# Matrix inversion, GLA gates and key products moved among the attention heads of a two-layer hybrid trunk

## The chip, the cores and the metric

One core of one Trainium2 chip runs the whole program. The metric is the device time of one execution in microseconds (us), the median of three runs. TensorE (PE), VectorE (DVE), ScalarE (ACT), GpSimd (POOL) and the DMA queues of SyncE work in parallel, each through its own list of instructions in order, and meet at semaphores.

## The reference

Two decoder layers on 256 tokens of width 1024, all float32. Each layer projects the normalised input once and splits the columns among three mixers: RWKV-7 (4 heads of 64), attention (6 heads of 64) and gated linear attention, GLA (6 heads of 64).

```python
def step(state, inp):                      # RWKV-7, per token
    r_t, w_t, k_t, v_t, a_t, b_t = inp
    sa = jnp.einsum('bhvk,bhk->bhv', state, a_t)
    state = (state * w_t[:, :, None, :] + sa[..., None] * b_t[:, :, None, :]
             + v_t[..., None] * k_t[:, :, None, :])
    return state, jnp.einsum('bhvk,bhk->bhv', state, r_t)
...
lg = jax.nn.log_sigmoid(gd @ gate_up + gate_b) / GLA_GATE_TAU      # GLA, chunks of 64
b = jnp.cumsum(lg, axis=2)
q_in, k_in = q * jnp.exp(b), k * jnp.exp(-b)
att = jnp.where(causal, jnp.einsum('bnihk,bnjhk->bnhij', q_in, k_in), 0.0)
state_next = state * decay_n[..., None] + kv_n
```

The three results are joined, projected by `w_out` and added to the input; then comes a SwiGLU mixer, dense in layer 0 and top 2 of 8 experts in layer 1, and at the end one more norm.

## The kernel before

Everything stays in SBUF with channels on the partitions. A layer runs 17 projection units (`project(l, u)`, L498) into two PSUM banks in turn; ScalarE takes each out (`take`) and, behind some, rounds the next weight tiles to their high part (`round_tile`, L1306), whose rest VectorE computes (`split_tiles`, L1738). Units 12 to 16 are run between the attention heads. For a head, `scores` (L736) makes the product of queries and keys, VectorE scales it and finds the maximum (`soft_max`, L1859), ScalarE takes the exponential (`exponentials`, L1422), VectorE divides (`soft_scale`, L1873), `turn_probs` (L753) transposes, ScalarE copies (`take_head`, L1436) and `attend` (L763) multiplies with the values.

RWKV-7 is computed in chunks of 64 tokens. `rwkv_products` (L574) transposes the four operands of the scan, `pairwise` (L595) forms products of 64x64 blocks, and the unit lower triangular blocks are inverted by doubling: `level0`, then five levels of `invert_product` (L618) and `invert_update` (L634). Each level goes TensorE, ScalarE (`take_product`, L1468), TensorE, VectorE (`update_inverse`, L1921), with a mask of GpSimd beside (L468). The solves (`rwkv_solve_nv`, `rwkv_solve_c`) follow, and `rwkv_scan` (L682) goes through the four chunks with an output block of `w_out` (`out_block`, L845) behind each.

GLA has its gates (`gla_gates`, L777: a matmul, then Abs, Relu, Exp and Ln on ScalarE, a difference and a running sum on VectorE, two Exp on ScalarE), token-major keys (`gla_token_major`), `gla_pairwise`, four steps of state (`gla_scan`, L807, each waiting for VectorE's `gla_state`, L1941), `gla_inside` and `gla_norm` (L839).

Before the change the inversion begins behind the last head, and GLA's steps stand between its levels. The order is written out by hand, separately for each engine. Where TensorE would wait, `hold` (L484) issues matmuls on constants whose result is not read. The weights come in slots of a ring by DMA, each asked for when an earlier slot is used up.

Of the kernel before, what the change touches and what calls it, by code (L numbers as in the profile page):

```python
# [160 lines left out]
def build_trunk(nc, xT, pos, con, par, lora, small, v1, router, w_in, w_out, w_ffn, w_moe, out):  # L161
    with ExitStack() as ctx:
# [59 lines left out]

        tw = part(T)
        sw, aa, gg, At, kk, Kt, Bt, bonus, wt = (part(RP * T, RP) for _ in range(9))
        u_low = rounded("u_low", "lent", [P, KB, T], lent_at[0])
        tokm = part(4 * NT * 256, 4, NT)
# [5 lines left out]
        MT, X, ML, Y, T1 = (mats[:, i, 0:512].rearrange("p (a b c) -> p a b c", a=2, b=4) for i in range(5))  # L232
# [6 lines left out]
        nv, c0, uu = tmpA, tmpB, kk  # L239
# [11 lines left out]
        ktok = av  # L251
        gst = sb("gst", [P, GP, P])
        gtmp = sb("gtmp", [P, GP, P])
# [220 lines left out]
        def _(pe):  # L474
# [99 lines left out]
            def rwkv_products(l):  # L574

                pe.wait_ge(S("score_taken"), 6 * l + 6)
                for q, src in enumerate((At, Bt, Kt, ym)):
# [28 lines left out]
            def level0(l):  # L606
                for g in range(2):
                    if g:
                        hold(4)
                    pe.wait_ge(S("y0_ready"), 2 * l + g + 1)  # L610
                    pe.wait_ge(S("tok_taken"), 4 * l + 4)
                    for m in range(4):
                        for r in rows_of:
                            last = mm(bank[4 + g][r, m * CH:(m + 1) * CH], T1[r, g, m, :], C("eye", CH)[r, :],
                                      start=True, stop=True)
                    last.then_inc(S("m0_done"), 1)

            def invert_product(l, lev):  # L618

                for g in range(2):  # L620
                    i = l * 10 + (lev - 1) * 2 + g
                    pe.wait_ge(S("level_part"), i + 1)
                    if lev == 1:
                        pe.wait_ge(S("x0_ready"), 2 * l + g + 1)
                    else:
                        pe.wait_ge(S("x_updated"), l * 8 + (lev - 2) * 2 + g + 1)
# [7 lines left out]
            def invert_update(l, lev):  # L634
                for g in range(2):
                    i = l * 10 + (lev - 1) * 2 + g
                    pe.wait_ge(S("t1_taken"), i + 1)
                    if lev < 5:
                        for m in range(4):
                            for r in rows_of:  # L640
                                last = mm(bank[4 + g][r, m * CH:(m + 1) * CH], Y[r, g, m, :], T1[r, g, m, :],
                                          start=True, stop=True)
                        last.then_inc(S("xd_done"), 1)
# [6 lines left out]
            def rwkv_solve_nv(l):  # L650

                pe.wait_ge(S("pair_taken"), l * 8 + 4)
                for g in range(2):
                    for m, (t, p) in enumerate(hm):
                        c = p * P + g * HD
                        for r in rows_of:
                            last = mm(bank[4][r, t * T + c:t * T + c + HD], MT[r, g, m, :], tokm[r, 3, t, c:c + HD],
                                      start=True, stop=True)
                last.then_inc(S("nv_done"), 1)
                for q, r in enumerate(rows_of):  # L660
                    for g in range(2):
                        for m, (t, p) in enumerate(hm):
                            c = p * P + g * HD
                            at = p * T + t * P + q * CH
                            last = mm(bank[5][g * HD:(g + 1) * HD, at:at + CH], tokm[r, 0, t, c:c + HD], Y[r, g, m, :],
# [16 lines left out]
            def rwkv_scan(l):  # L682
# [4 lines left out]
                for n in range(NCH):  # L687
# [11 lines left out]
                    if n < NCH - 1:  # L699
                        for p in range(RP):  # L700
                            cc = slice(p * P, (p + 1) * P)
                            mm(bank[4][:, cc], tokm[rows, 1, t, cc], uu[rows, t, cc], start=True, stop=False)
                            last = mm(bank[4][:, cc], tokm[rows, 2, t, cc], tokm[rows, 3, t, cc], start=False, stop=True)
# [3 lines left out]
                for q, r in enumerate(rows_of):  # L707
                    for g in range(2):
                        for m, (t, p) in enumerate(hm):
# [4 lines left out]
                            last = mm(o, tokm[r, 3, t, c:c + HD], X[r, g, m, :], start=False, stop=True,  # L714
# [21 lines left out]
            def scores(l, h):  # L736
# [8 lines left out]
                else:  # L745
                    pe.wait_ge(S("score_taken"), i - 1)
                for t in range(NT):
                    n = (t + 1) * P
                    last = mm(bank[4 + g][:, t * P:t * P + n], aqk[r, p, t * P:(t + 1) * P], aqk[r, 3 + p, 0:n],
# [27 lines left out]
            def gla_gates(l):  # L777
                pe.wait_ge(S("proj_taken"), l * NU + NU)
                for p in range(GP):
                    b = bank[p // 2]  # L780
# [26 lines left out]
            def gla_scan(l, n):  # L807
# [4 lines left out]
                elif n < 3:  # L812
                    hold(n + 2, 1, T)
# [348 lines left out]
            for l in range(2):  # L1162
# [26 lines left out]

                scores(l, 0)  # L1190
                scores(l, 1)
                for h in range(5):
                    project(l, 12 + h)
                    turn_probs(l, h)
                    if h < 4:
                        scores(l, h + 2)
                    else:
# [12 lines left out]

                invert_product(l, 1)
                invert_update(l, 1)
                hold(4)
# [1107 lines left out]
```

## Time and profile before

| What | Value |
|---|---|
| Time, median of three runs | 1639.97 us (1639.36 to 1640.21) |
| Profiled execution: its own time, its span | 1639.91 us, 1638.1 us |
| TensorE busy | 1618.7 us, 99% |
| VectorE, ScalarE, GpSimd busy | 1250.5, 1020.6, 20.9 us |
| Layer 0, first `scores` to first matmul of `rwkv_scan` | 83.95 to 169.59 us |
| The same in layer 1 | 484.91 to 570.43 us |

The span is from the first to the last instruction, and the time holds 1.8 us around it. Most of the span is the mixers behind (dense and experts); the two stretches in the last rows are where the change lies. A busy share counts every matmul, those of `hold` too.

### The profile page before, as it was taken

The numbers are of one execution on the slowest core, as the hardware profiler recorded it, in microseconds if no ns is written. First come the engines' busy times: TensorE is split into PE (matmuls) and PEld (weight loads), VectorE is DVE, ScalarE is ACT, GpSimd is POOL, SyncE is SP. The second block draws the span as 40 slices with busy tenths as digits, with TensorE's granted clock in tenths as the row PEclk, the third lists the DMA queues.
The fourth block names the chain that finished last, engine by engine and source line by source line (L and its number), as shares of the span: only waits on it lengthen the run. The fifth ranks groups of instructions, "written<-read, shape, count | busy, mean of one in ns | idle before, by whom it ended". The sixth has DMA issues, their size and how long they took to land.

```text
span 1638.1 us, 31718 instructions
## 1 busy us (share of the span) xinstructions
PE 1618.7 (99%) x12998; PEld 1463.6 (89%) x12998; DVE 1250.5 (76%) x1795; ACT 1020.6 (62%) x1606; POOL 20.9 (1%) x24
## 2 busy tenths in 40 slices
PE   9999999999999999999999999999999999999997
PEld 9779899999977888899998998999989999989986
DVE  6735565555673558989889989889989979998996
ACT  5533344434444336777777777678778677777775
POOL 0002000000000100000000000000000000000000
PEclk9999999999999999999999999999999999999999
DMA  7430134455342026999999999999999999999992
GB/s 277 155 131 14 52 142 175 176 188 200 124 155 103 3 94 254 369 372 356 355 333 356 352 365 358 354 331 363 359 364 362 354 332 362 350 362 360 353 361 90
DMA packets 41207, 430.65 MB, mean 263 GB/s; under 512 B 4960, under 2 KB 5216, under 8 KB 6384
## 3 DMA queue, kind: packets, MB, share of 16 engines
q1 hardware_dynamic: 41072, 428.73, 70.1%
q8 instruction: 100, 1.64, 0.4%
q14 instruction: 35, 0.29, 0.0%
HBM read 427.66 MB, written 1.05 MB: 262 GB/s over the span
## 4 chain that ended last, share of the span: by engine, by line
PE 95%; DVE 3%; DMA 1%; ACT 1%; SPq 0%; issue 0%; DVEq 0%; ACTq 0%
PE bank L1083 39%; PE bank L1097 19%; PE bank L935 7%; PE bank L521 5%; PE bank L962 4%; PE bank L510 3%; PE bank L865 2%; PE bank L487 1%; PE bank L1152 1%; DMA rts<-in_router 1%; PE bank L1134 1%; PE bank L873 1%; PE bank L1063 1%; PE bank L544 1%; PE bank L481 1%; PE bank L630 1%
## 5 line engine op out<-in xcount | busy, mean ns | idle before, releaser
L1083 PE MATMUL bank<-w_high,x_low 128*96 128x256 f32 x1792 | 502.1, 280 | 0.0
L1083 PE MATMUL bank<-w_high,x_high 128*96 128x256 f32 x1792 | 501.2, 280 | 0.5 <-ACT x_high L1620 0.5
L2197 DVE TENSOR_TENSOR ring_low<-ring,w_high 128x1024 fp32r<-128x1024 f32 x256 | 301.3, 1218 | 26.1 <-ACT w_high L1595 25.2
L1083 PEld LDWEIGHTS bank<-w_high,x_high 128*96 128x96 f32 x1792 | 290.4, 162 | 16.3 <-issue 0.6
L1083 PEld LDWEIGHTS bank<-w_high,x_low 128*96 128x96 f32 x1792 | 290.1, 162 | 0.0
L1083 PE MATMUL bank<-ring_low,x_high 128*96 128x256 f32 x1024 | 287.7, 281 | 0.0
L1595 ACT ACTIVATE w_high<-ring 128x1024 fp32r<-128x1024 f32 x256 | 256.2, 1054 | 0.0
L2197 DVE TENSOR_TENSOR lent_low<-lent,w_high 128x1024 fp32r<-128x1024 f32 x192 | 225.6, 1215 | 9.1 <-ACT w_high L1595 9.1
L1083 PE MATMUL bank<-lent_low,x_high 128*96 128x256 f32 x768 | 215.7, 281 | 0.0
L1595 ACT ACTIVATE w_high<-lent 128x1024 fp32r<-128x1024 f32 x192 | 192.4, 1056 | 0.0
L1083 PEld LDWEIGHTS bank<-ring_low,x_high 128*96 128x96 f32 x1024 | 165.7, 162 | 8.7
L1670 ACT ACTIVATE hcol<-bank 128x96 fp32r<-128x96 f32 x224 | 55.6, 248 | 185.5 <-PE bank L1152 185.5
L1097 PE MATMUL bank<-down_odd_high,hcol 128*96 128x512 f32 x448 | 164.6, 408 | 1.2 <-DVE hcol L2235 1.2
L1097 PE MATMUL bank<-down_even_high,hcol 128*96 128x512 f32 x448 | 164.5, 408 | 0.0
L1083 PEld LDWEIGHTS bank<-lent_low,x_high 128*96 128x96 f32 x768 | 124.2, 162 | 6.7
L935 PE MATMUL bank<-u_parts,f_high 128*128 128x256 f32 x704 | 127.8, 283 | 0.8 <-DVE ring_low L2054 0.4
L935 PEld LDWEIGHTS bank<-u_parts,f_high 128*128 128x128 f32 x704 | 109.8, 192 | 1.1 <-DVE ring_low L2054 0.6
L1097 PE MATMUL bank<-ring_low,hcol 128*96 128x512 f32 x256 | 100.9, 394 | 0.0
L935 PE MATMUL bank<-u_parts,ring_low 128*128 128x256 f32 x352 | 99.6, 283 | 0.0
L1097 PEld LDWEIGHTS bank<-down_odd_high,hcol 128*96 128x96 f32 x448 | 72.7, 162 | 24.9 <-DVE lent_low L2232 1.6
L2232 DVE TENSOR_TENSOR ring_low<-ring,down_even_high 128x1024 fp32r<-128x1024 f32 x64 | 77.9, 1217 | 21.6 <-ACT down_even_high L1668 21.6
L1097 PEld LDWEIGHTS bank<-down_even_high,hcol 128*96 128x96 f32 x448 | 72.4, 162 | 23.3
(348 smaller groups left out, 3124.5 us busy)
## 6 DMA issues: line engine op xcount, KB each, us to landing
ring<-in_moe SPq DMA_DIRECT2D x128, 1536.0 KB, 8.5
lent<-in_moe SPq DMA_DIRECT2D x96, 1536.0 KB, 8.7
ring<-in_ffn SPq DMA_DIRECT2D x22, 1536.0 KB, 6.4
ring<-in_w_in SPq DMA_DIRECT2D x17, 1536.0 KB, 6.1
ring<-in_w_out SPq DMA_DIRECT2D x4, 1536.0 KB, 6.2
ring<-in_w_out SPq DMA_DIRECT2D x2, 1024.0 KB, 4.9
ring<-in_w_in SPq DMA_DIRECT2D x2, 768.0 KB, 7.1
ring<-in_w_in SPq DMA_DIRECT2D x2, 576.0 KB, 4.0
```

The source lines that it names most:

```text
L481: last = mm(norm_bank(n)[:, 0:T], ones, uT[:, k, :], start=(k == 0), stop=(k == KB - 1))
L510: last = mm(b[:, 0:AW], uT[:, k, t * P:(t + 1) * P], w[:, k, :], start=(k == 0), stop=(k == KB - 1))
L521: last = mm(b[:, i2 * T:(i2 + 1) * T], w[x][:, k, :], (u_high, u_low)[y][:, k, :], start=(k + x + y == 0), stop=(k == KB - 1 and x == 1))
L865: last = mm(bank[OUT_BANKS[m // 2]][:, (m % 2) * T:(m % 2 + 1) * T], w[x], (mix_high, mix_low)[y][:, OUT_ORDER[i], :], start=(i == 0 and m ...
L935: last = mm(bank[4 + c % 2][:, m * T:(m + 1) * T], w[x], u_parts[:, y, k, :], start=(start and x + y == 0), stop=(k == KB - 1 and x == 1), ...
L962: last = mm(bank[m // 2][:, (m % 2) * T:(m % 2 + 1) * T], w[x][:, m * P:(m + 1) * P], h_parts[:, c % 2, y, :], start=(first and m % 2 + x ...
L1083: last = mm(bank[4 + par][0:CAP, 0:2 * P], x_parts[e // 2 % 2][x][:, 4 * q + k, e % 2, :], w[y], start=(q + k + x + y == 0), stop=(q == 1 ...
L1097: last = mm(bank[6 + b][0:CAP, :], hcol[:, par, x, :], w[y][:, b * 512:(b + 1) * 512], start=(c % ET == 0 and x + y == 0), stop=(c % ET == ...
L1595: a(w_high[:, c % 2, q, :], half(slot(c % MRING), q), ACT.Copy).then_inc(S("high_ready"), 1)
L1670: a(hcol[:, c % 2, 0, :], bank[2 + c % 2][:, 0:CAP], ACT.Copy).then_inc(S("hcol_high_ready"), 1)
L2197: tt(half(low_slot(c % MRING), q), half(slot(c % MRING), q), w_high[:, c % 2, q, :], ALU.subtract).then_inc(S("low_ready"), 1)
L2232: tt(down_half(low_slot(c % MRING)), down_half(slot(c % MRING)), d_high[c % 2][:, :], ALU.subtract).then_inc(S("down_low_ready"), 1)
```

## The change

The inversion of layer l is put among heads 0 to 5, with the projections 12 to 16 between its levels; the gates, the scan operands and the first key products go ahead of or behind projection 12. Behind the heads stand key products, solves and GLA's states in turn, then `gla_inside`, `gla_norm` and the scan with its output blocks as before. The orders of ScalarE and VectorE are rewritten to match. To make room in PSUM, all heads use bank 4 for their scores (before 4 and 5 in turn), so each `scores` waits until VectorE has taken the one before; `rwkv_products` uses banks 2 and 3 twice (before 2 to 5); both groups of the inverse X lie in bank 5, so that VectorE updates X with one instruction instead of two; and the gates use banks 5 and 7. Several SBUF buffers get other places (the inversion's matrices leave `mats`, whose space now holds rounded weights; the gates use part of `mixT` and `lent`), which changes no instruction's size. Of the `hold` matmuls in this stretch 9 of 32 are left.

```diff
                     if q == 0:
-                        pe.wait_ge(S("sw_ready"), l + 1)
+                        pe.wait_ge(S("kk_floor"), l + 1)
+                    elif q == 1:
                         pe.wait_ge(S("bonus_ready"), l + 1)
-                    if q == 2:
-                        pe.wait_ge(S("gg_ready"), l + 1)
-                    if q == 3 and l == 1:
-                        pe.wait_ge(S("v_gate"), 1)
+                    else:
+                        pe.wait_ge(S("tok_taken"), 4 * l + q - 1)
                     for t in range(NT):
                         for p in range(RP):
                             x = src[:, p, t * P:(t + 1) * P] if q < 3 else ym[:, 4 + p, t * P:(t + 1) * P]
-                            last = nc.tensor.transpose(bank[2 + q][:, t * T + p * P:t * T + (p + 1) * P], x, ident)
+                            last = nc.tensor.transpose(bank[2 + q % 2][:, t * T + p * P:t * T + (p + 1) * P], x, ident)
                     last.then_inc(S("tok_done"), 1)
...
-                elif n < 3:
-                    hold(n + 2, 1, T)
+                elif n > 1:
+                    hold(3, 1, T)
...
                 scores(l, 0)
+                rwkv_products(l)
                 scores(l, 1)
-                for h in range(5):
-                    project(l, 12 + h)
-                    turn_probs(l, h)
-                    if h < 4:
-                        scores(l, h + 2)
-                    else:
-                        pe.wait_ge(S("kk_floor"), l + 1)
-                        hold(3, 2)
-                    attend(l, h)
+                gla_gates(l)
+                project(l, 12)
+                pe.wait_ge(S("tok_taken"), 4 * l + 4)
+                pairwise(l, 0, None, Bt, At)
+                turn_probs(l, 0)
+                scores(l, 2)
+                attend(l, 0)
+                level0(l)
+                project(l, 13)
+                invert_product(l, 1)
+                turn_probs(l, 1)
+                scores(l, 3)
+                invert_update(l, 1)
+                attend(l, 1)
+                invert_product(l, 2)
+                project(l, 14)
+                invert_update(l, 2)
+                turn_probs(l, 2)
+                scores(l, 4)
+                invert_product(l, 3)
+                attend(l, 2)
+                invert_update(l, 3)
+                project(l, 15)
+                invert_product(l, 4)
+                turn_probs(l, 3)
+                scores(l, 5)
+                invert_update(l, 4)
+                attend(l, 3)
+                invert_product(l, 5)
+                project(l, 16)
+                turn_probs(l, 4)
+                attend(l, 4)
+                invert_update(l, 5)
                 turn_probs(l, 5)
-                gla_gates(l)
-                rwkv_products(l)
-                pe.wait_ge(S("pt_taken"), 6 * l + 6)
-                hold(7)
-                pe.wait_ge(S("tok_taken"), 4 * l + 2)
-                pairwise(l, 0, None, Bt, At)
+                hold(3, 1, T)
                 attend(l, 5)
-                level0(l)
-                invert_product(l, 1)
-                invert_update(l, 1)
-                hold(4)
-                invert_product(l, 2)
-                invert_update(l, 2)
-                invert_product(l, 3)
-                hold(7)
-                gla_token_major(l)
-                invert_update(l, 3)
-                invert_product(l, 4)
-                gla_pairwise(l)
-                invert_update(l, 4)
-                invert_product(l, 5)
-                gla_scan(l, 0)
-                invert_update(l, 5)
-                gla_scan(l, 1)
                 pe.wait_ge(S("y_updated"), l * 10 + 10)
                 pairwise(l, 1, None, Kt, At)
-                gla_scan(l, 2)
+                gla_token_major(l)
                 rwkv_solve_nv(l)
-                gla_scan(l, 3)
+                gla_pairwise(l)
                 pe.wait_ge(S("scan_inputs"), 4 * l + 4)
                 pairwise(l, 2, None, Bt, ym)
-                gla_inside(l)
+                gla_scan(l, 0)
                 pairwise(l, 3, None, Kt, ym)
                 rwkv_solve_c(l)
+                for n in range(1, NCH):
+                    gla_scan(l, n)
+                gla_inside(l)
                 gla_norm(l)
                 rwkv_scan(l)
...
+                for q, x in enumerate((tok_a, tok_b, tok_k, tok_v)):
+                    act.wait_ge(S("tok_done"), 4 * l + q + 1)
+                    a(flat(x), bank[2 + q % 2][:, :], ACT.Copy).then_inc(S("tok_taken"), 1)
+                act.wait_ge(S("gz_done"), l + 1)
+                act.wait_ge(S("negb_ready"), l + 1)
+                act.wait_ge(S("scan_inputs"), 4 * l + 4)
+                for p in range(GP):
+                    z, c = bank[5 + p // 2 * 2][:, (p % 2) * T:(p % 2 + 1) * T], slice(p * T, (p + 1) * T)
+                    last = a(hE[:, c], z, ACT.Abs, bias=PR(l, "gb", p))
+                    a(hEi[:, c], z, ACT.Relu, scale=-1.0, bias=negb[:, p:p + 1])
+                exponentials(0)
+                exponentials(1)
+                link(last)
+                link(a(hE, hE, ACT.Exp, scale=-1.0))
+                a(hE, hE, ACT.Ln, bias=1.0).then_inc(S("gln_ready"), 1)
+                take(l, 12)
+                take_head(0)
+                exponentials(2)
+                take(l, 13)
+                take_product(1)
+                take_head(1, False)
+                exponentials(3)
+                take_values(1)
+                act.wait_ge(S("gcs_ready"), l + 1)
+                link(a(hE, hU, ACT.Exp, scale=1.0 / 16))
+                a(hEi, hU, ACT.Exp, scale=-1.0 / 16).then_inc(S("gdecay_ready"), 1)
+                take_product(2)
+                take(l, 14)
+                take_head(2)
+                take_product(3)
+                exponentials(4)
+                take(l, 15)
+                take_product(4)
+                take_head(3, False)
+                exponentials(5)
+                take_values(3)
+                take_product(5)
+                take(l, 16)
+                take_head(4)
+                take_head(5, False)
...
+                act.wait_ge(S("nv_done"), l + 1)
+                a(flat(nv), bank[4][:, :], ACT.Copy).then_inc(S("nv_taken"), 1)
+                act.wait_ge(S("wt_done"), l + 1)
+                a(flat(wt), bank[5][:, :], ACT.Copy).then_inc(S("wt_taken"), 1)
+                act.wait_ge(S("c_done"), l + 1)
+                a(flat(c0), bank[4][:, :], ACT.Copy).then_inc(S("c_taken"), 1)
                 act.wait_ge(S("ao_taken"), 3 * l + 3)
                 round_mix(2, 5)
                 for i in range(2):
                     round_out(l, i)
...
+                dve.wait_ge(S("rksum_done"), l + 1)
+                tt(bonus[:, :, :], bank[3][:, :].rearrange("p (a t) -> p a t", a=RP), v_, ALU.mult)\
+                    .then_inc(S("bonus_ready"), 1)
+                split_tiles(l, 18, 19)
+                soft_max(0)
+                soft_max(1)
+                split_tiles(l, 20, 21)
+                soft_scale(0)
+                take_pairs()
+                soft_max(2)
+                soft_scale(1)
+                take_level0()
+                soft_max(3)
+                dve.wait_ge(S("gln_ready"), l + 1)
+                link(stt(hE, hEi, -1.0, hE, ALU.mult, ALU.subtract))
+                v.tensor_tensor_scan(hU, C("reset", 768), hE, 0.0, ALU.mult, ALU.add)\
+                    .then_inc(S("gcs_ready"), 1)
                 update_inverse(1)
+                soft_scale(2)
                 update_inverse(2)
-                dve.wait_ge(S("gdecay_ready"), l + 1)
+                soft_max(4)
                 q3 = gqk[:, 0:3, :].rearrange("p a t -> p (a t)")
                 k3 = gqk[:, 3:6, :].rearrange("p a t -> p (a t)")
-                tt(k3, k3, gEi[:, :], ALU.mult)
-                stt(q3, q3, 0.125, gE[:, :], ALU.mult, ALU.mult).then_inc(S("gk_ready"), 1)
-                v.tensor_copy(lgc[:, :, :], gE[:, :].rearrange("p (a t) -> p a t", a=GP)[:, :, CH - 1::CH])\
-                    .then_inc(S("gstate_ready"), 1)
-                dve.wait_ge(S("gstate_ready"), l * NCH + 1)
+                dve.wait_ge(S("gdecay_ready"), l + 1)
+                dve.wait_ge(S("proj_taken"), l * NU + 13)
+                tt(k3, k3, hEi, ALU.mult).then_inc(S("gk_ready"), 1)
+                soft_scale(3)
                 update_inverse(3)
-                take_gla_pairs()
+                soft_max(5)
+                stt(q3, q3, 0.125, hE, ALU.mult, ALU.mult)
+                v.tensor_copy(lgc[:, :, :], hE.rearrange("p (a t) -> p a t", a=GP)[:, :, CH - 1::CH])
+                soft_scale(4)
                 update_inverse(4)
-                gla_state(0)
+                soft_scale(5)
                 update_inverse(5)
-                gla_state(1)
-                for n, (dst, mask) in ((1, (MT, "strict")), (2, (T1, "incl")), (3, (X, "incl"))):
+                v.memset(gst[:, :, :], 0.0).then_inc(S("gstate_ready"), 1)
+                v.memset(qkf[:, 0:12 * CH], 0.0)
+                v.memset(st[:, 0:RP, :], 0.0).then_inc(S("state_ready"), 1)
...
+                mask_pairs(1, MT, "strict")
+                take_gla_pairs()
+                mask_pairs(2, T1, "incl")
+                gla_state(0)
+                mask_pairs(3, X, "incl")
+                gla_state(1)
+                gla_state(2)
...
-                v.memset(st[:, 0:RP, :], 0.0).then_inc(S("state_ready"), 1)
...
```

## Rows read from the trace of the kernel before

**Rows 1.** The page, chain that ended last, by engine.

```profile
PE 95%; DVE 3%; DMA 1%; ACT 1%; SPq 0%; issue 0%; DVEq 0%; ACTq 0%
```

**Rows 2.** Busy time by stretch (us, busy and count by engine, clock, DMA).

```profile
83.95:169.59 85.64, 83.35 (x1170) 70.87 (x1169) 42.59 (x93) 33.68 (x80) 10.29 (x10) 1.00 0.19 69
484.91:570.43 85.52, 83.36 (x1170) 70.89 (x1169) 43.24 (x94) 33.69 (x80) 10.38 (x10) 1.00 0.19 69
```

**Rows 3.** Timeline of TensorE: start, us, instruction, idle before.

```profile
524.97 1.73 PE L487 MATMUL bank<-cst 128*128 128x128 f32 x14
```

**Rows 4.** Timeline of TensorE among the heads, layer 1.

```profile
484.91 0.93 PE L749 MATMUL bank<-aqk 64*128 64x128 f32 x8
...
491.77 0.55 PE L760 MATMUL bank<-cst,ypad 128*128 128x128 f32 x3
492.24 0.92 PE L749 MATMUL bank<-aqk 64*128 64x128 f32 x4
493.09 0.43 PE L772 MATMUL bank<-ypad,av 128*64 128x128 f32 x2
...
493.89 5.43 PE L510 MATMUL bank<-ring,uT 128*128 128x384 f32 x16
```

**Rows 5.** Timeline of TensorE in the inversion, layer 1.

```profile
535.16 1.34 PE L630 MATMUL bank<-mats 64*64 64x64 f32 x32
536.32 0.68 PE L641 MATMUL bank<-mats 64*64 64x64 f32 x16
...
538.23 0.63 PE L630 MATMUL bank<-mats 64*64 64x64 f32 x16
```

**Rows 6.** Timeline of VectorE, layer 1.

```profile
486.99 0.55 DVE L1866 SCALAR_TENSOR_TENSOR ypad<-bank,cst 128x384 f32<-128x384 f32 x1
487.57 0.61 DVE L1869 TENSOR_REDUCE mxn<-ypad 128x1 f32<-128x128 f32 x2
...
531.22 0.95 DVE L1917 SCALAR_TENSOR_TENSOR combB<-combB 128x768 f32<-128x768 f32 x1
532.20 2.17 DVE L1918 TENSOR_TENSOR_SCAN ypad<-cst,combB 128x768 f32<-128x768 f32 x1
...
534.60 0.41 DVE L1930 TENSOR_TENSOR mats<-bank,mats 128x256 f32<-128x256 f32 x1
...
539.65 1.48 DVE L1957 SCALAR_TENSOR_TENSOR gqk<-gqk,combB 128x768 f32<-128x768 f32 x1
```

**Rows 7.** Timeline of ScalarE, layer 1.

```profile
485.51 2.00 ACT L1315 ACTIVATE tile_high<-ring 128x1024 fp32r<-128x1024 f32 x2
...
492.35 0.49 ACT L1442 ACTIVATE ypad<-bank 128x384 f32<-128x384 f32 x1
```

**Rows 8.** Timeline of GpSimd, layer 1.

```profile
531.61 3.29 POOL L468 TENSOR_TENSOR mats<-mats,cst 128x256 f32<-128x256 f32 x2 [0.44 <-PE bank L630]
535.92 1.41 POOL L468 TENSOR_TENSOR mats<-mats,cst 128x256 f32<-128x256 f32 x2 [1.03 <-PE bank L630]
```

**Rows 9.** Timeline of the three engines, GLA's states to the scan, layer 1.

```profile
551.56 0.56 DVE L1945 TENSOR_TENSOR gtmp<-bank,cst 128x384 f32<-128x384 f32 x1 [2.54 <-PE bank L821]
...
552.75 0.56 DVE L1948 TENSOR_TENSOR gst<-gst,lgc 128x384 f32<-128x384 f32 x1
...
565.81 0.60 ACT L1499 ACTIVATE ypad<-bank 128x512 f32<-128x512 f32 x1 [3.65 <-PE bank L833]
...
567.50 1.12 PE L842 MATMUL bank<-ypad,cst 128*128 128x512 f32 x2 [0.21 <-ACT ypad L1502]
...
570.43 0.62 PE L693 MATMUL bank<-st,lent 128*64 128x128 f32 x4 [1.37 <-DVE st L2004]
```

**Rows 10.** Granted clock in 573 to 574 us; chain's pieces, layer 0 and 1.

```profile
573.00:574.00 1.00, 1.00 (x5) 1.00 (x6) 0.93 (x4) 0.98 (x2) 0.00 (x0) 0.50 0.00 0
...
171.94 3.06 PE bank L865 x24
...
573.00 4.34 PE bank L865 x24
```

More of the change, by code:

```diff
@@ L221, in build_trunk @@
         og = sb("og", [P, 3, T])
+        gate_at = lent_at[0] - T
         tw = part(T)
-        sw, aa, gg, At, kk, Kt, Bt, bonus, wt = (part(RP * T, RP) for _ in range(9))
+        kk, wt, sw, aa, gg, At, Kt, Bt, bonus = (part(RP * T, RP) for _ in range(9))
         u_low = rounded("u_low", "lent", [P, KB, T], lent_at[0])
-        tokm = part(4 * NT * 256, 4, NT)
+        part(KB * T)
+        tok_v = part(NT * 256, NT)
         lc = sb("lc", [P, RP, NCH])
@@ L229, in build_trunk, with blocks @@
         tmpA, tmpB, tmpC = (tmps[:, i, :, :] for i in range(3))
-        MT, X, ML, Y, T1 = (mats[:, i, 0:512].rearrange("p (a b c) -> p a b c", a=2, b=4) for i in range(5))
+        gst = sb("gst", [P, GP, P])
+        gtmp = sb("gtmp", [P, GP, P])
+        tok_a, tok_b, tok_k = sw, aa, tmpC
+        def blocks(x):
+            return x.rearrange("p (a b c) -> p a b c", a=2, b=4)
+        mask_part = nc.alloc_sbuf_tensor_at("mask_part", [P, 512], F32, offset=address["gst"])
+        inverse_t = nc.alloc_sbuf_tensor_at("inverse_t", [P, 512], F32, offset=address["std"])
+        MT, Y, T1 = (blocks(x.rearrange("p a t -> p (a t)")) for x in (tmpA, tmpB, mixT[:, 0:RP, :]))
+        ML, X = blocks(mask_part[:, :]), blocks(inverse_t[:, :])
         rows_of = [slice(q * CH, (q + 1) * CH) for q in range(2)]
@@ L250, in build_trunk @@
         gatt = qkf[:, 0:12 * CH].rearrange("p (g m c) -> p g m c", g=2, m=6)
[L251 to L253 removed]
+        hE = mixT[:, 5:8, :].rearrange("p a t -> p (a t)")
+        hEi, hU = (lent[:, gate_at + i * 768:gate_at + (i + 1) * 768] for i in range(2))
+        ktok = hEi.rearrange("p (t c) -> p t c", t=NT)
         lgc = sb("lgc", [P, GP, NCH])
@@ L634, in invert_update @@
             def invert_update(l, lev):
[L635 to L638, printed above, removed]
+                first = l * 10 + (lev - 1) * 2
+                if lev < 5:
+                    for g in range(2):
+                        pe.wait_ge(S("t1_taken"), first + g + 1)
                         for m in range(4):
                             for r in rows_of:
-                                last = mm(bank[4 + g][r, m * CH:(m + 1) * CH], Y[r, g, m, :], T1[r, g, m, :],
-                                          start=True, stop=True)
-                        last.then_inc(S("xd_done"), 1)
+                                last = mm(bank[5][r, g * T + m * CH:g * T + (m + 1) * CH], Y[r, g, m, :],
+                                          T1[r, g, m, :], start=True, stop=True)
+                    last.then_inc(S("xd_done"), 1)
+                for g in range(2):
+                    pe.wait_ge(S("t1_taken"), first + g + 1)
                     for m in range(4):
@@ L1881, in soft_scale @@
                     last.then_inc(S("prob_ready"), 1)
-                split_tiles(l, 18, 19)
-                soft_max(0)
-                soft_max(1)
-                split_tiles(l, 20, 21)
-                dve.wait_ge(S("rksum_done"), l + 1)
-                tt(bonus[:, :, :], bank[3][:, :].rearrange("p (a t) -> p a t", a=RP), v_, ALU.mult)\
-                    .then_inc(S("bonus_ready"), 1)
-                for h in range(6):
-                    soft_scale(h)
-                    if h < 4:
-                        soft_max(h + 2)
@@ new lines, in take_pairs @@
+                def take_pairs():
+                    for g in range(2):
+                        dve.wait_ge(S("pair_done"), l * 8 + g + 1)
+                        b = bank[2 + g][:, 0:4 * CH].rearrange("p (m c) -> p m c", m=4)
+                        tt(MT[:, g, :, :], b, C("strict", CH).unsqueeze(1).to_broadcast(m4), ALU.mult)\
+                            .then_inc(S("pair_taken"), 1)
+                        dve.wait_ge(S("pair_taken"), l * 8 + g + 1)
+                        tell(tt(T1[:, g, :, :], MT[:, g, :, :], C("lev", CH).unsqueeze(1).to_broadcast(m4), ALU.mult),
+                             "y0_ready", 2 * l + g + 1)
+                        tt(Y[:, g, :, :], T1[:, g, :, :], C("eye", CH).unsqueeze(1).to_broadcast(m4), ALU.add)\
+                            .then_inc(S("mt_ready"), 1)
```

117 lines of the change are left out of this document (30 added, 87 removed).

## Prediction

> **What bounds the kernel now.** I first read the page's chain that ended last: TensorE holds 95% of it [rows 1], so only time on TensorE's queue counts and whatever lies beside it on the other engines is free. Then the table by stretch for the part that the change reorders, from the first `scores` of a layer to the first matmul of `rwkv_scan`: 85.64 us in layer 0 and 85.52 us in layer 1 [rows 2]. The two layers are alike to 0.1 us, so I work in layer 1's times and double. In that stretch TensorE is listed busy for 83.36 us while VectorE works 43.2, ScalarE 33.7 and GpSimd 10.4. But "busy" hides waiting: `hold` issues matmuls whose result nobody reads, to keep the array running through a latency. Seven of them (x14, since an f32 one is two records) take 1.73 us, 0.25 each [rows 3]. The stretch has 3+7+4+4+7+3+4 = 32 of them, 8.1 us. With 85.52 - 83.36 = 2.2 us idle, the most that any reordering can win here is 10.3 us a layer; 75.2 us is real work.
>
> **What the reordering does to TensorE's queue.** 23 of the 32 fillers go: 9 stay (three ahead of `attend(5)`, three ahead of `gla_scan` 2 and 3 each), 2.25 us. The other matmuls are the same ones, with one exception: `scores(0)` and `scores(1)` stood together and ran in different halves of the array, both heads in about the time of one (0.93 us for x8, 0.92 for x4) [rows 4]. Now `rwkv_products` lies between them, which costs one more 0.85 us. Work is then 76.05 us. The rest of the sum is where TensorE waits without a filler. I lay the new orders of the three engines side by side, with these pieces from the rows: turn 0.47, scores 0.85, attend 0.8, a plain projection unit 5.4 [rows 4]; `invert_product` 1.16 and `invert_update` 1.91, for both groups [rows 5]; `soft_max` 1.2, the gate's difference 0.95, its running sum 2.17, an inverse update 0.4 per block and 0.7 for both in one [rows 6].
>
> Wait 1, `rwkv_products`. It shrinks from four banks to two, so its third source waits for ScalarE's copy of the first. ScalarE stands at `take(11)`, which brings two roundings that end at 487.5 [rows 7]; the copy adds 0.5. TensorE is there at 484.9 + 0.85 + 0.9 = 486.65 and goes on at 488.15: 1.5 us.
>
> Wait 2, `invert_product(2)`. VectorE's order is `soft_max(3)`, gate difference, running sum, `update_inverse(1)`. `soft_max(3)` cannot start before `scores(3)`, which TensorE reaches only behind projection 13. From the end of `scores(3)` VectorE needs 0.1 + 1.2 + 1.0 + 2.15 + 0.65 + 0.4 and a release of 0.15, 5.6 us in all; TensorE has `invert_update(1)` and `attend(1)` meanwhile, 1.9 + 0.8 = 2.7. Wait 2.8 us.
>
> Wait 3, `invert_product(5)`. The same shape: `soft_max(5)` waits for `scores(5)` behind projection 15, then come the scaling of q, the small copy of the chunk decays, `soft_scale(4)` and `update_inverse(4)`: 0.1 + 1.2 + 0.95 + 0.15 + 0.75 + 0.6 + 0.4 + 0.15 = 4.3 against 2.7. Wait 1.7 us. The scaling of q took 1.48 in the trace [rows 6], while GpSimd masked two blocks beside it; those masks take 0.7 to 1.6 us each [rows 8]. In the new order the last masks follow `t1_done` some 3 us ahead of it, so I take 0.95, the row of the op of like width; with 1.48 and a slowed copy the wait is 2.8, which goes to the range.
> The Trainium skill ("SBUF — State Buffer", Who interferes with whom) says that a VectorE instruction with two inputs in SBUF contends with one of GpSimd that reads it. By that rule alone the price hangs on the overlap, 1.7 us without and 2.8 with it; the rows agree with it as far as the slowed masks go.
>
> Wait 4, `attend(4)`: nothing lies between its turn and it, and ScalarE's copy of the turned probabilities takes 0.49 [rows 7] behind `take(16)`: 0.75 us. The filler that stood here is gone.
>
> Waits 5 to 9 are behind the inversion. `gla_scan(0)` waits for the two masked copies of `take_gla_pairs` with only `pairwise(2)` as cover: 0.55. `gla_scan(1)` is 0.15 late. `gla_scan(2)` and `(3)` wait for `gla_state`, 551.56 to 553.31 and so 1.9 us with its releases [rows 9]; before, an `invert_update`, a `pairwise` or the solve filled that, now three fillers of 0.75: 1.15 each, 2.3. `gla_norm` waits for ScalarE's four copies and squares; 565.81 to 567.50 [rows 9] plus the release is 1.85. Before, `pairwise(3)` and `rwkv_solve_c` lay there and left 0.21; now `gla_inside` stands directly ahead. In exchange the 1.37 us wait ahead of the scan [rows 9] goes, since the zeroing of `st` moves ahead of the output splits on VectorE and ScalarE has copied `c0` early; it is in the 10.3 already.
>
> Other moved work lies under cover. The four key-product copies and six gate operations of ScalarE run under projection 12, the masks of GpSimd under projections 13 to 15, the first MT, T1 and Y products of VectorE under `scores(2)` and `attend(0)`. Were that last cover gone, `level0` would be some 1 us late. No DMA moves on the queue of SyncE; slots of the input weights are freed up to 26 us later by the laid-out times (projection 16 ends at about 545 for 519), which is still before the output blocks and the first mixer slots need them.
>
> Sum for a layer: 76.05 + 2.25 + 1.5 + 2.8 + 1.7 + 0.75 + 0.55 + 0.15 + 2.3 + 1.85 = 89.9 us, against 85.5: 4.4 us more, 8.8 for both. Bounds of the waits: all 15% shorter and neither q effect, 5.3; 15% longer and the slowed q, 14.5.
>
> **The clock.** The 1.37 us wait occurs in both layers. In layer 0 the granted clock stayed full and 24 matmuls of the first output block took 3.06 us; in layer 1 it read 0.50 some 3 us after the wait, the 1.2 GHz level, and they took 4.34 [rows 10]. A fall costs about 1.3 us, and of two waits one caused it. The new order has six waits of 1.15 us or more in each layer, so I take two falls a layer, four less the one of before, 3.8 us. None more is 0; ten is 11.5.
> The Trainium skill ("TensorE: Matmul & The Clock Gate", What's actually happening) states that the array's clock is halved by default and released by activity. That speaks against exchanging fillers for empty waits; if it fell at all twelve waits the sum would be 1639.9 + 8.8 + 14.1 = 1662.8, if at none 1647.4. In this stretch and the scan behind it the trace has the one fall.
>
> The profiled execution took 1639.91 us, 0.06 under the median of 1639.97, so the sum needs no correction: 1639.9 + 8.8 + 3.8 = 1652.5.
>
> **Rivals.** (a) Faster: the projections among the heads cover every wait of the inversion, so waits 1 to 4 (6.75 us a layer) do not occur. Then a layer takes 83.1, the total is 4.7 us lower, 1635.2. It decides from 4.4 of those 6.75 us upward, and makes the 0.2% from 6.05. For it: VectorE and ScalarE are half idle in the stretch. Against: queues run in order, and waits 2 and 3 come from where `soft_max` stands, not from load. (b) No difference: the waits are real but a third shorter (3.9 us of 11.6) and the clock falls no oftener, which gives 2 x 0.5 - 1.3 and 1640, or wait 2 alone fails, 2 x 1.6, and 1643. For it: my cover times leave out what TensorE's own queueing hides. Against: the rows' own releases of 0.1 to 0.2 us are in them. (c) The clock falls at most waits or stays low through the sparse 64x64 matmuls behind the heads: those 20 us at half rate where issue sets the pace cost another 5 to 10 us; 1662 to 1672. For it: the fall in layer 1 and 23 fillers less. Against: layer 0. (d) The expert stage, bound by its transfers, swallows the delay: 1640. The chain's 1% for DMA [rows 1] speaks against it, and the transfers wait for freed slots anyway.
>
> **Chances.** Forecast 0.72, (a) 0.07, (b) 0.08, (c) 0.10, (d) 0.03. 0.2% is 3.3 us, about what a measurement of this kernel can tell from no change. Slower by over 0.2%: the forecast and (c), 0.82; within: (b) and (d), 0.11; faster: 0.07. The range runs from 1639.9 + 5.3 less the fall of before, 1644, to 1639.9 + 14.5 + 6.6, 1661.
>
> **What would show it.** In the profile after: TensorE idle ahead of L630's second and fifth pair by 2 to 3 us, released by VectorE's inverse update; idle ahead of the third group of key transposes released by ScalarE; idle of 1.8 us ahead of the norm's matmul on `ypad` and none ahead of `st`; two idles of 1.1 us in the GLA states; at least one more stretch at granted clock 0.50 in each layer; from first scores to scan about 90 us plus the falls. I am wrong if waits 2 and 3 are under 1 us, or if the stretch is shorter than 85.5 us; and if the stretch is longer by 4.4 us but the total is not, (d) holds.

## The result and the profile after

The changed kernel takes 1662.49 us (median of four runs, 1658.25 to 1665.91), the one before 1640.09 us on the same chip: ratio 1.0133, 95% interval 1.0121 to 1.0145. It is 1.3% slower. Forecast were 1652.5 us and a range of 1644 to 1661. The profiled execution took 1663.92 us, with a span of 1662.1 us against 1638.1.

Busy time by stretch of the changed kernel, with the same two stretches as in [rows 2], then five pieces for their granted clock (the last column but two):

```profile
84.00:182.06 98.06, 90.01 (x1124) 73.88 (x1123) 39.89 (x87) 33.05 (x77) 7.82 (x10) 0.87 0.17 60
497.86:595.36 97.50, 88.73 (x1123) 72.78 (x1122) 41.15 (x89) 33.03 (x77) 7.82 (x10) 0.88 0.17 61
160.00:183.00 23.00, 20.70 (x119) 16.90 (x115) 7.41 (x12) 5.69 (x10) 0.00 (x0) 0.50 0.00 1
583.00:596.00 13.00, 10.95 (x67) 8.48 (x66) 4.36 (x6) 2.17 (x5) 0.00 (x0) 0.50 0.00 1
504.50:511.00 6.50, 6.50 (x31) 6.02 (x30) 2.77 (x5) 5.60 (x16) 0.00 (x0) 0.52 0.00 0
115.50:118.50 3.00, 3.00 (x7) 1.57 (x6) 0.00 (x0) 0.00 (x0) 0.03 (x1) 0.56 0.00 0
531.20:534.50 3.30, 3.30 (x13) 1.97 (x9) 0.00 (x0) 0.57 (x2) 1.26 (x2) 0.50 0.00 0
```

The stretches grew by 12.4 and 12.0 us; that is all of the 24. Layer 0's mixer and layer 1's beginning behind it took 315.80 us for 315.32, the end of the kernel 1066.74 for 1067.67, 1 us less since the fall of the clock in layer 1's scan [rows 10] is absent. The mean granted clock of the stretches is 0.87 and 0.88, where it was 1.00: TensorE ran at 1.2 GHz for all of 160 to 183 us and all of 583 to 596, and for three shorter pieces among the heads, of 3.5, 6.9 and 3.5 us. The executions that were not profiled show the same: their times follow the mean granted clock of the whole run, 1658.25 us at 0.987, 1661.07 at 0.986, 1665.91 at 0.982. The executions of the kernel before that were measured beside the experiments have 0.996 to 0.999.

Where TensorE stood idle in layer 0 (timeline of TensorE; idle before and its releaser in brackets):

```profile
87.22 1.12 PE L603 MATMUL bank<-cst,lent 128*128 128x128 f32 x8 [1.28 <-ACT lent L1477]
113.35 1.15 PE L639 MATMUL bank<-inverse_t,mask_part 64*64 64x64 f32 x32 [2.15 <-DVE tmps L1949]
140.97 1.15 PE L639 MATMUL bank<-inverse_t,mask_part 64*64 64x64 f32 x32 [1.12 <-DVE tmps L1949]
146.06 0.43 PE L783 MATMUL bank<-ypad,av 128*64 128x128 f32 x2 [0.58 <-ACT ypad L1462]
156.73 0.88 PE L827 MATMUL bank<-gqk,gst 128*128 128x64 f32 x6 [0.56 <-DVE aqk L1955]
166.08 1.54 PE L827 MATMUL bank<-gqk,gst 128*128 128x64 f32 x6 [0.26 <-DVE gst L1967]
171.03 1.54 PE L827 MATMUL bank<-gqk,gst 128*128 128x64 f32 x6 [0.26 <-DVE gst L1967]
179.20 2.08 PE L853 MATMUL bank<-ypad,cst 128*128 128x512 f32 x2 [1.73 <-ACT ypad L1538]
```

These are the predicted waits at their predicted places, by their predicted releasers: 1, 2, 3, 4, 5, the two GLA states and the norm. The 1.37 us ahead of `st` [rows 9] is gone. The 0.15 us ahead of `gla_scan(1)` does not show. Look at the durations too. The product of GLA's state and queries (six records) takes 1.54 us at 166 us and took 0.88 at 156.73; the norm's matmul 2.08 against 1.12 [rows 9]. And the two state waits read 0.26 us here but 0.97 in layer 1, where the clock was still full for the first of them: at half rate three fillers last 1.65 us instead of 0.83 and eat the wait. The wait shrank and nothing was won.

VectorE ahead of wait 2, layer 0 (timeline):

```profile
108.43 0.56 DVE L1900 SCALAR_TENSOR_TENSOR ypad<-bank,cst 128x384 f32<-128x384 f32 x1 [5.92 <-PE bank L760]
109.02 0.61 DVE L1903 TENSOR_REDUCE mxn<-ypad 128x1 f32<-128x128 f32 x2
109.55 0.95 DVE L1984 SCALAR_TENSOR_TENSOR mixT<-lent,mixT 128x768 f32<-128x768 f32 x1
110.53 1.76 DVE L1985 TENSOR_TENSOR_SCAN lent<-cst,mixT 128x768 f32<-128x768 f32 x1
112.21 0.67 DVE L1945 TENSOR_TENSOR inverse_t<-bank,inverse_t 128x512 f32<-128x512 f32 x1
```

VectorE had been idle for 5.92 us when `scores(3)` released it, with the running sum waiting behind. The sum took 1.76 us, not the 2.17 of [rows 6]: there GpSimd was masking beside it, here not.

### The profile page after: what moved, and what is told of

The parts are those of the page before. It is cut to its first block, busy times and chain, and to the rows that moved or that the text cites. A ratio compares the mean times of both kernels' runs of the same rounds, so it can differ in the third digit from the quotient of the medians.

```text
span 1662.1 us, 31516 instructions
## 1 busy us (share of the span) xinstructions
PE 1629.8 (98%) x12906; PEld 1467.5 (88%) x12906; DVE 1246.6 (75%) x1785; ACT 1021.9 (61%) x1606; POOL 15.8 (1%) x24
## 4 chain that ended last, share of the span: by engine, by line
PE 94%; DVE 3%; ACT 1%; DMA 1%; issue 0%; SPq 0%; DVEq 0%; ACTq 0%
PE bank L1094 38%; PE bank L1108 19%; PE bank L946 7%; PE bank L534 6%; PE bank L973 4%; PE bank L523 3%; PE bank L876 2%; PE bank L1163 1%; DMA rts<-in_router 1%; PE bank L1145 1%; PE bank L884 1%; PE bank L1074 1%; PE bank L557 1%; PE bank L639 1%; PE bank L494 1%; PE bank L844 1%
## 5 line engine op out<-in xcount | busy, mean ns | idle before, releaser
L1094 PEld LDWEIGHTS bank<-ring_low,x_high 128*96 128x96 f32 x1024 | 165.6, 162 | 8.7
```

Of the source, the lines that this page charges most:

```text
L1094: last = mm(bank[4 + par][0:CAP, 0:2 * P], x_parts[e // 2 % 2][x][:, 4 * q + k, e % 2, :], w[y], start=(q + k + x + y == 0), stop=(q == 1 ...
```

## The experiments

Theory: of the 22 us, 6 to 7 are the waits and the order, and the rest is the clock, which falls in waits that no filler covers and stays low for 3.5 to 24 us. Rival: the waits and the order cost everything, the clock is beside the point. Times are medians; each ratio is to the kernel before, run beside it on the same chip, with its 95% interval.

**1 to 3. Fillers put back, no wait shortened.** The edit at one place (the others have the same form; the first line only makes sure that the bank is free):

```diff
                 attend(l, 1)
+                pe.wait_ge(S("proj_taken"), l * NU + 13)
+                hold(9, 0)
                 invert_product(l, 2)
```

> The changed kernel with fillers (matmuls on constants whose result is not read) in front of eight waits of a layer: 6 ahead of the third group of key transposes, 9 ahead of the second level's product, 5 ahead of the fifth's, 3 ahead of attend(4), 3 ahead of the first GLA state step, 7 instead of 3 ahead of steps 2 and 3, 8 ahead of GLA's norm. No wait gets shorter. Clock theory (of the 22 us lost, about 17 are half clock and 6 are waits): no stretch at granted clock 0.50 but the last one, first scores to scan 88.6 to 90 us in both layers, 1644 to 1649 us. Rival, the waits and the order alone cost the 22 us and the low clock is beside the point: 1658 to 1666 us as in the changed kernel, since TensorE is released at the same moments.

Measured 1645.42 us, ratio 1.0031 (1.0020 to 1.0043). The stretches, with the clock at 1.00:

```profile
83.93:172.79 88.86, 88.59 (x1207) 75.14 (x1207) 39.88 (x87) 33.08 (x77) 7.83 (x10) 1.00 0.19 67
488.17:577.06 88.89, 88.62 (x1208) 75.16 (x1207) 41.15 (x89) 33.08 (x77) 7.83 (x10) 1.00 0.19 67
```

With 83 and 85 more matmul records a stretch became 9.2 and 8.6 us shorter. What is left over [rows 2] is 3.2 and 3.4 us, the price of waits and order. The fillers hardly outlast the waits: those of wait 2 take 2.22 us from the first to the product behind them, where 2.15 were idle.

> Only the fillers among the heads (6, 9, 5 and 3). Clock theory: the low stretches that start among the heads go, those behind the inversion stay; of the 18.4 us that I read as half clock some 6 are among the heads, so 1655 to 1658 us. Rival: 1658 to 1666.

> Only the fillers behind the inversion (3, 7, 7 and 8). Clock theory: the long low stretches at the GLA states (24 and 14 us of the profile) go, worth 12 us: 1649 to 1652 us. Rival: 1658 to 1666.

Fillers among the heads alone: 1653.82 us, 1.0071 (1.0050 to 1.0092). Behind the inversion alone: 1653.13 us, 1.0068 (1.0049 to 1.0088). Both parts matter about alike. The heads were worth more than I expected, the tail less, and each time lies just outside its range (1655 to 1658, 1649 to 1652); single runs of these kernels spread over 6 to 7 us, those of experiment 1 over 2. The places agree: with the tail filled, no low stretch is left behind the inversion; with the heads filled, TensorE is low from 158.9 to 182.9 us in layer 0 and from 582.1 to 589.0 in layer 1. One fall stayed where there are fillers, 90.6 to 94.1 us in layer 0, behind no idle time of 0.2 us or more.

**4. The kernel before, without its fillers.** All seven `hold` calls of [rows 3]'s stretch removed.

> The kernel before without its 32 fillers in the stretch of each layer (those elsewhere stay), everything else as it was. Clock theory: the latencies that they covered are now empty and the clock falls in them, at least once per layer and for several us: 1643 to 1655 us, slower than 1640. Rival (the fillers only pass time that must be waited anyway, and some last longer than the wait): 1637 to 1640 us.

1652.16 us, 1.0068 (1.0051 to 1.0085). The profiled execution was the slowest of the four, 1656.19 us. Its stretches, and in each 16.5 of the 27 and 24 us that it spent at the lower level:

```profile
84.24:178.78 94.54, 86.72 (x1106) 73.94 (x1105) 42.89 (x93) 33.47 (x79) 10.19 (x10) 0.86 0.18 63
494.13:587.91 93.78, 85.64 (x1105) 72.66 (x1105) 43.48 (x94) 33.29 (x79) 10.18 (x10) 0.87 0.17 63
160.00:176.50 16.50, 16.38 (x221) 15.47 (x222) 4.65 (x9) 3.03 (x7) 0.00 (x0) 0.52 0.01 2
569.50:586.00 16.50, 16.38 (x221) 15.24 (x220) 5.02 (x9) 3.21 (x7) 0.00 (x0) 0.51 0.00 1
```

So the old order has the same weakness. Its fillers were worth 11 us, though they compute nothing.

**5. VectorE's gates ahead of `soft_max`** (on top of experiment 1; likewise the scaling of q, the decay copy and `soft_scale(4)` ahead of `soft_max(5)`, and the fillers there cut to one each):

```diff
                 take_level0()
-                soft_max(3)
                 dve.wait_ge(S("gln_ready"), l + 1)
                 link(stt(hE, hEi, -1.0, hE, ALU.mult, ALU.subtract))
                 v.tensor_tensor_scan(hU, C("reset", 768), hE, 0.0, ALU.mult, ALU.add)\
                     .then_inc(S("gcs_ready"), 1)
+                soft_max(3)
                 update_inverse(1)
```

> The kernel with all fillers (the first experiment), and on VectorE the gate difference and running sum ahead of soft_max(3) instead of behind it, the scaling of q, the decay copy and soft_scale(4) ahead of soft_max(5); the 9 and 5 fillers of those two places cut to 1 each. Theory, waits 2 and 3 of the prediction come from where soft_max stands: 3.3 us less a layer, stretch 85.6 to 86 us against 88.9, 1639 to 1640 us. Rival, VectorE's load among the heads sets these waits, so that they move to the next product or head: 1643 to 1646 us and TensorE idle at other levels.

1641.06 us, 1.0006 (0.9997 to 1.0016); the stretch is 86.17 us in layer 0 and 86.19 in layer 1, 2.7 less. VectorE's timeline:

```profile
102.21 0.95 DVE L1994 SCALAR_TENSOR_TENSOR mixT<-lent,mixT 128x768 f32<-128x768 f32 x1
103.19 1.76 DVE L1995 TENSOR_TENSOR_SCAN lent<-cst,mixT 128x768 f32<-128x768 f32 x1
108.21 0.56 DVE L1911 SCALAR_TENSOR_TENSOR ypad<-bank,cst 128x384 f32<-128x384 f32 x1 [3.26 <-PE bank L763]
...
109.33 0.68 DVE L1956 TENSOR_TENSOR inverse_t<-bank,inverse_t 128x512 f32<-128x512 f32 x1
```

The sum now fits into the idle time under the projection, and the inverse update follows `soft_max(3)` directly. The theory of these two waits holds: where `soft_max` stood, not load; the time lies 1 us above its range, as the stretches lost 2.7 us and not 3.3.

**6. ScalarE's two roundings behind the key copies** (on top of experiment 1):

```diff
-                for u in range(8 + l, 12):
+                for u in range(8 + l, 11):
                     take(l, u)
+                take_bank(l, 11)
...
                     a(flat(x), bank[2 + q % 2][:, :], ACT.Copy).then_inc(S("tok_taken"), 1)
+                for n in ROUND_AFTER[11]:
+                    round_tile(l, n)
```

> The first experiment with ScalarE's two roundings of take(11) behind the four copies of the key products instead of ahead, and the 6 fillers there removed. Theory (wait 1 is those 2 us of rounding): 1.3 to 1.5 us less a layer, 1642 to 1643 us. Rival, the copies themselves with two banks set the wait: at least 0.6 us of idle stays ahead of the third group and the roundings now delay the heads; 1645 us or more.

1643.59 us, 1.0020 (1.0011 to 1.0030); stretch 87.94 and 87.92 us, 0.9 less. The time lies between the theory's range and the rival's. An idle of 0.34 us stays ahead of the third group where it was 1.28, which I read as the copy itself with two banks. Both had a share; the rounding's is the larger.

**7. The second half of the solve behind GLA's step 0** (on top of experiment 1):

```diff
                 gla_scan(l, 0)
+                rwkv_solve_wt(l)
+                gla_scan(l, 1)
                 pairwise(l, 3, None, Kt, ym)
                 rwkv_solve_c(l)
-                for n in range(1, NCH):
-                    gla_scan(l, n)
+                gla_scan(l, 2)
+                gla_scan(l, 3)
```

> The first experiment with the second half of the solve (wt) behind GLA's step 0, the fourth key products and c behind step 1, VectorE's masks in the matching order, so that only step 3 waits behind fillers. Theory (each step needs 1.9 us of other work behind it, and the changed kernel leaves two without): 1.9 us less a layer, 1641 to 1642 us. Rival, the total work between the first keys and the norm is fixed by VectorE's chain, so nothing is gained: 1645 us.

1643.22 us, 1.0019 (1.0010 to 1.0029). The interval overlaps that of experiment 1, so the gain rests on the profile: 87.75 us in layer 0, 1.1 less than there; in layer 1 it was 89.53, with a fall of the clock from 494.8 to 498.3 us, ahead of which TensorE had been idle nowhere for 0.2 us. The gain is smaller than the 1.9 expected. Some 0.6 us of the difference are the single fillers put ahead of steps 1 and 2: TensorE spent 0.3 us on each while VectorE's state was already there.

**8. All of these together**, and the last level's update ahead of `attend(4)`, the second key products ahead of `attend(5)`. 26 fillers a layer are left.

> The three together, and the last level's update ahead of attend(4), the second key products ahead of attend(5), the solve's first half ahead of the token-major keys, in place of six fillers. If the waits add up as in the prediction's sum: 88.9 - 3.3 - 1.4 - 1.9 - 1.3 = 81 to 82 us per stretch, no low clock, 1630 to 1632 us, below both kernels. Rival: some waits share one cause or the clock falls again with fewer fillers; 1636 to 1645 us.

1635.32 us, ratio 0.9967 (0.9954 to 0.9979): faster than both kernels, with the inversion still among the heads. Its range, 1630 to 1632, and the rival's both missed it. Of the 4.6 us between the spans (1633.5 and 1638.1), 3.4 lie in the two stretches and 1.1 behind the second, where the fall of the clock [rows 10] is absent.

```profile
83.81:167.69 83.88, 83.28 (x1157) 69.72 (x1156) 39.86 (x87) 32.61 (x77) 7.82 (x10) 1.00 0.20 71
483.04:566.89 83.85, 83.25 (x1157) 69.69 (x1156) 41.12 (x89) 32.61 (x77) 7.82 (x10) 1.00 0.20 71
```

From 88.9 the three edits take 2.7 + 0.9 + 1.1 = 4.7, which leaves 84.2; measured 83.9. They add up. The later heads brought 0.3, not the 1.3 expected: `gla_pairwise` now waits for ScalarE's copy of the token-major keys, 0.96 us where no filler stands (experiment 11), and four fillers are spent there.

**9 and 10. Which waits behind the inversion.** Both have the fillers among the heads; one has 8 ahead of the norm as well, the other 3, 7 and 7 at GLA's steps.

> The changed kernel with the fillers among the heads and, behind the inversion, only the 8 ahead of GLA's norm, the longest wait there. Theory A (each empty wait puts the clock at risk, also the short ones of 0.56 and 0.97 us at the GLA steps between sparse 64x64 matmuls): the long low stretches still begin near the first or second GLA step, 1651 to 1656 us like the kernel with fillers among the heads alone (1653.8). Theory B (only waits over 1 us do it): no low stretch behind the inversion, 1645 to 1647 us.

> The changed kernel with the fillers among the heads and, behind the inversion, only those at the GLA steps (3, 7, 7), none ahead of the norm. Theory A: the long stretches go, the 1.73 us wait ahead of the norm can still cost a short fall in the scan, as in the kernel before: 1645 to 1649 us. Theory B: the norm's wait alone brings the long ones, 1651 to 1656 us.

Norm only: 1660.27 us, 1.0123 (1.0096 to 1.0150), no better than without the norm's fillers: experiment 2 had 1.0071 (1.0050 to 1.0092). That it is worse is the clock again, by the mean granted clock of the executions (0.984 to 0.991 here, 0.988 to 0.995 there); why it fell more is open, and the two were measured on different chips. Its waits and its clock, TensorE's timeline of layer 0 and busy time by stretch:

```profile
156.57 0.88 PE L830 MATMUL bank<-gqk,gst 128*128 128x64 f32 x6 [0.56 <-DVE aqk L1965]
163.73 0.88 PE L830 MATMUL bank<-gqk,gst 128*128 128x64 f32 x6 [0.97 <-DVE gst L1977]
167.31 1.54 PE L830 MATMUL bank<-gqk,gst 128*128 128x64 f32 x6 [0.49 <-DVE gst L1977]
```

```profile
167.00:176.00 9.00, 8.63 (x65) 8.21 (x66) 3.40 (x4) 1.64 (x4) 0.00 (x0) 0.50 0.00 0
569.50:589.00 19.50, 18.92 (x118) 17.11 (x115) 7.22 (x12) 4.86 (x8) 0.00 (x0) 0.50 0.00 1
90.70:94.00 3.30, 3.30 (x17) 3.30 (x17) 2.05 (x4) 3.30 (x12) 0.00 (x0) 0.50 0.00 0
```

In layer 0 the clock fell at 165.6 us, behind waits of 0.56 and 0.97 us; in layer 1 at 568.4, behind a wait of 0.56 alone. So theory B is wrong here: no wait over 1 us stood ahead of these falls. But waits are not all of it. In the same run the clock also fell among the heads, at 90.6 and 500.2 us, where fillers stood and TensorE had been idle nowhere for 0.2 us.

Steps only: 1651.84 us, 1.0076 (1.0060 to 1.0093); in its profile layer 1 kept the full clock (88.88 us, as in experiment 1) and layer 0 fell (90.25 us). The norm's matmul, and busy time in the fall:

```profile
171.22 2.07 PE L857 MATMUL bank<-ypad,cst 128*128 128x512 f32 x2 [1.73 <-ACT ypad L1548]
169.80:183.30 13.50, 12.08 (x44) 9.73 (x44) 3.53 (x7) 9.54 (x14) 0.00 (x0) 0.50 0.01 2
```

This fall began 0.2 us into the norm's wait, behind 2.9 us of 64x64 blocks, and lasted 13.7 us, through the norm, a step of the scan and its output block; it cost 1.4 us in the stretch and 4.0 behind it. By its time, 1651.84, and its length this run is what theory B had named for it (1651 to 1656), and theory A's 1645 to 1649 missed; experiment 9 lies 4 us above A's range. What the two show together is that neither kind of wait is harmless: the short ones between sparse blocks and the long one each had a long fall behind or in it.

**11. The fastest version without fillers** (26, not the 29 named in the expectation).

> The fastest version so far (all three edits and the later heads, 1635.3 us) without its 29 fillers of the stretch. Its waits are fewer and shorter (about 4 to 5 us a layer instead of 9). Clock theory: the ones left, the third GLA step and the norm, are enough for falls behind the inversion: 1638 to 1650 us, slower than with them. Rival (with the long waits gone fillers only take time): 1633 to 1635 us.

1657.41 us, 1.0098 (1.0065 to 1.0130): 22 us slower than with them, above the clock theory's range, and the largest effect of all. It stands on the order with the shortest waits: five of 0.34 to 1.83 us a layer, 5.4 us in all. Busy time by stretch:

```profile
84.09:175.63 91.54, 86.00 (x1105) 71.13 (x1104) 39.87 (x87) 32.61 (x77) 7.82 (x10) 0.87 0.18 65
153.20:183.30 30.10, 26.48 (x186) 22.64 (x185) 10.68 (x18) 12.06 (x17) 0.00 (x0) 0.52 0.00 1
```

The lower level held for 31 us in layer 0 and 34 in layer 1, into the scan with its output blocks. The five executions are ordered by their mean granted clock: 1647.53 us at 0.988, 1656.38 at 0.981, 1657.41 and 1657.59 at 0.980, 1662.30 at 0.977.

## Why the prediction was wrong

It had the sign and the waits right, and failed at one step: the clock.

**Order and waits, +8.8 us forecast, 6.6 measured** (88.86 and 88.89 us with the clock full, against [rows 2]). Each wait was found where it was said. Sizes, forecast and measured: 1.5 and 1.28; 2.8 and 2.15; 1.7 and 1.12; 0.75 and 0.58; 0.55 and 0.56; 1.15 each and 0.97; 1.85 and 1.73. The idle times sum to 9.4 us a layer for 11.6; counted from the first filler to the work behind it, in experiment 1, they are 10.6, which leaves the 1.1 us by which a stretch beat the sum. (Two terms were added up slightly off: wait 2's give 2.95 and wait 3's 1.6, and 32 fillers at 0.247 us are 7.9, not 8.1.) The largest miss is wait 2, and 0.4 us of it is the running sum at 1.76 us instead of the 2.17 of [rows 6]. I had asked whether GpSimd's neighbourhood slowed the scaling of q (it took 0.95 us, as I chose) and not whether it had slowed the sum. The Trainium skill ("SBUF — State Buffer", Who interferes with whom) has VectorE instructions with two inputs in SBUF contend with GpSimd's reads; the two durations, 2.17 us beside a mask and 1.76 without, agree.

**The clock, +3.8 us forecast, about 17 measured.** The failed step reads "A fall costs about 1.3 us" and "I take two falls a layer". 1.3 us was the cost of the one fall in the trace, which ended in the dense output block [rows 10]. I used it as a unit price. In the changed kernel the fall behind the inversion lasted 24 us in layer 0 and 13.8 in layer 1, through GLA's states and the norm. The number of falls, two in layer 0 and three in layer 1, was near the four that I took; five at 1.3 us would still have given a time within the range. Their length was not: 52 us at the lower level, where the one fall before had 3.5. By experiment 1 against the changed kernel they cost 9.2 + 8.6 us in the stretches, less the 1 us of the one before, 16.8 in all. Placed by the same matmuls in both traces, the short fall of layer 0 cost 1.5 us and the long one 7.7, the two short ones of layer 1 4.4 and the long one 4.2. (By the medians the kernel lost 22.4 us, of which 6.6 leave 15.8 for the clock.)

Rival (c) named this, with the right mechanism and a chance of 0.10; its 1662 to 1672 us holds the result. Its argument, that 23 fillers less leave the sparse part bare, deserved the larger chance. Against it I set layer 0, where a 1.37 us wait left the clock full. That one wait in two says little of twelve others: what stood ahead of and behind the new ones, 64x64 blocks in the main, was not in the argument. The Trainium skill ("TensorE: Matmul & The Clock Gate", What's actually happening) has a halved clock as the default and activity as what releases it; experiment 1, where more matmuls brought the granted clock back to 1.00, agrees. In the prediction a fall at each of twelve waits gave 1662.8 us. The measured 1662.5 lies beside that by accident, as the falls were five and long.

**The other rivals.** (a) The projections cover all waits: no, all four were there. With the orders mended the gain came, 1635.3 us, about (a)'s 1635.2, though by other means, as fillers and moved work behind the inversion have a share. (b) and (d) did not occur: the waits were there and the clock fell oftener, and the time behind the stretches was the same to 1 us.

**What stays open.** What tips the clock. In layer 0 it fell while 64x64 blocks ran, 2.4 us behind a wait of 0.56 us. Experiments 2, 7 and 9 have falls behind no idle time of 0.2 us or more, four in all, each within half a microsecond of the start of the projection behind the gates' narrow matmuls (16 partitions); experiments 1, 5, 6 and 8 have the same matmuls and no fall in their profiles. So bare waits are shown to bring more time at the lower level, and not to be needed for a fall; whether sparse matmuls alone can do it, no run isolates. Why a fall lasts 3.5 us here and 34 there is open too. Nor is it shown why executions of one kernel differ, though their mean granted clock differs with their time.

## What to carry to other kernels

Before work is interleaved to win time that fillers hold, split the old cover into real latency and clock keeping: the second does not go away when the first is hidden. Price a fall of TensorE's clock by how long it lasts, not by how often it comes: in these traces each microsecond at the lower level cost 0.3 to 0.4 us, and a fall lasted 3.5 to 34 us. Those among the heads, with a projection behind, ended within 3.5 to 10 us; those behind the inversion held for 7 to 34, even where output blocks followed. And on an in-order engine put long ready work ahead of the instruction that waits for a late operand; two moved pieces of VectorE's list were worth 2.7 us a layer.

## What the hardware showed that I had not expected

With no work changed, 26 fillers a layer are worth 22 us (1635.3 against 1657.4). The clock was halved for 10 and 21 us behind waits of only 0.56 and 0.97 us between 64x64 matmuls (experiment 9), and for 3.5 us behind no such wait at all. Low stretches of 23 and 30 us occurred while the timeline listed TensorE as busy for 88 to 90% of them: "busy" at 1.2 GHz looks like "busy" at 2.4, and only the granted clock or the duration of a known matmul (0.88 or 1.54 us) tells.
